# A one-core decoder layer in split fp32: seven small edits between the first and the last norm

## The diff under test

The page numbers are read in four groups between the first weight loads, not in one block. The tables of the mixing are loaded by SyncE's queue (GpSimd issued them before), and the masking waits for the spatial weights alone. GpSimd, not ScalarE, casts the high part of weight unit 1, and ScalarE takes every third of the first norm's 16 evictions instead of every second. GpSimd scales the residual behind the low parts of the second MLP group, not ahead of them. The last norm's first halves of streams 0 and 1 are turned within the last product's first half. Stream 3 is normalised by TensorE: it multiplies `res` by a diagonal of the gain (built by GpSimd in `w_raw`), adds the rank-two term of (-mean, std) by (gain, bias) and ScalarE scales the sum by 1/std. One score product and one cast of ScalarE also move in their queues. Hunks that only allocate tiles or semaphores, or adapt a count, are left out below.

```diff
@@ -349,7 +356,7 @@
             bank = (s_bank[0], s_bank[1], t_bank, o_bank)[q % 4]
-            return hf, k, bank[:, 0:WIDE[hf]], q % 2 == 1
+            return hf, k, bank[:, 0:WIDE[hf]], q % 3 == 2
 
...
@@ -388,7 +395,7 @@
 
-        TURNS = [(0, 0), (0, 1), (1, 0), (1, 1), (2, 0), (2, 1), (3, 0), (4, 0), (3, 1), (4, 1)]
+        TURNS = [(0, 0), (1, 0), (0, 1), (1, 1), (2, 0), (2, 1), (3, 0), (4, 0), (3, 1), (4, 1)]
 
...
@@ -495,13 +502,16 @@
             sp.dma_start(ptab[:, :], page_table.rearrange("(a b) p -> a (b p)", a=1)).then_inc(pages_loaded, 16)
+            pages = []
             for u in range(STAGE, 8):
                 load_first(u)
+                if u == 3:
+                    sp.wait_ge(pages_loaded, 16)
+                if u in (3, 4, 5, 6):
+                    pages += [sp.value_load(ptab[0:1, n:n + 1], min_val=0, max_val=n_pool - 1)
+                              for n in range(4 * (u - 3), 4 * (u - 2))]
             sp.dma_start(s_cst[:, :], s_consts[:, S_ROWS:]).then_inc(s_const_loaded, 16)
             sp.dma_start(s_rows[:, :], s_consts[:, 0:S_ROWS]).then_inc(s_const_loaded, 16)
-            sp.wait_ge(pages_loaded, 16)
-            pages = [sp.value_load(ptab[0:1, n:n + 1], min_val=0, max_val=n_pool - 1)
-                     for n in range(NB * PAGES)]
             for n in range(2):
...
@@ -538,6 +548,16 @@
                 load_keys(n)
+            sp.wait_ge(m_ready, 6)
+            sp.wait_ge(kv_out[0], 16 * 6)
+            sp.wait_ge(kv_out[1], 16 * 6)
+            sp.dma_start(wsp[:, :, :], w_spatial).then_inc(wsp_loaded, 16)
+            for j, row in enumerate((lnc_g, lnc_b)):
+                sp.dma_start(lnc[:, j, :], row.to_broadcast([P, W_C])).then_inc(g_loaded, 16)
+            for g in range(GROUPS):
+                j, g2 = divmod(g, 2)
+                sp.dma_start(bsp[HD * g2:HD * (g2 + 1), j, :],
+                             b_spatial[g:g + 1, :].to_broadcast([HD, CHUNK])).then_inc(g_loaded, 16)
             sp.wait_ge(lo_done, IN_UNITS + RING)
...
@@ -562,6 +582,8 @@
             for j, row in enumerate((ln2_g, ln2_b)):
+                sp.dma_start(gb[j:j + 1, :], row).then_inc(gb_loaded, 16)
+            for j, row in enumerate((ln2_g, ln2_b)):
                 sp.dma_start(ln2[:, j, :], row.to_broadcast([P, D_MODEL])).then_inc(ln2_loaded, 16)
...
@@ -572,11 +594,11 @@
                 store(n // 2, (1, 0)[n % 2], y_pool_done, n + 1)
-            store(3, 0, y_dve_done, 1)
-            store(3, 1, y_dve_done, 2)
+            store(3, 0, y_act_done, 1)
+            store(4, 0, y_dve_done, 1)
+            store(3, 1, y_act_done, 2)
             store(2, 0, y_pool_done, 6)
-            store(4, 0, y_dve_done, 3)
-            store(4, 1, y_dve_done, 4)
+            store(4, 1, y_dve_done, 2)
 
...
@@ -587,7 +609,7 @@
             def lo_part(slot, stage, u):
-                pool.wait_ge(hi_done, u)
+                pool.wait_ge(hi_done, u - 1)
                 for a in range(0, KT * P, 2 * P):
...
@@ -605,7 +627,13 @@
                                    ALU.subtract).then_inc(w0_lo if a < 3 else lo_done, 1)
-            lo_part(1, 1, 1)
+            pool.wait_ge(w_loaded[1], 16)
+            pool.tensor_copy(w_hi[:, 1, :], w_raw[:, 1, :]).then_inc(w1_hi, 1)
+            pool.wait_ge(w1_hi, 1)
+            for a in range(4):
+                part = slice(2 * P * a, 2 * P * (a + 1))
+                pool.tensor_tensor(w_lo[:, 1, part], w_raw[:, 1, part], w_hi[:, 1, part].bitcast(F32),
+                                   ALU.subtract).then_inc(w1_lo if a < 3 else lo_done, 1)
             lo_part(2, 2 % STAGE, 2)
...
@@ -635,28 +663,18 @@
 
-            pool.wait_ge(m_ready, 6)
-            pool.wait_ge(kv_out[0], 16 * 6)
-            pool.wait_ge(kv_out[1], 16 * 6)
-            for j, row in enumerate((lnc_g, lnc_b)):
-                pool.dma_start(lnc[:, j, :], row.to_broadcast([P, W_C])).then_inc(g_loaded, 16)
-            pool.dma_start(wsp[:, :, :], w_spatial).then_inc(g_loaded, 16)
-            for g in range(GROUPS):
-                j, g2 = divmod(g, 2)
-                pool.dma_start(bsp[HD * g2:HD * (g2 + 1), j, :],
-                               b_spatial[g:g + 1, :].to_broadcast([HD, CHUNK])).then_inc(g_loaded, 16)
             pool.wait_ge(wbd_zero, 1)
                                w_spatial[0:NQ, :, 0:NQ]).then_inc(wbd_loaded, 16)
-            pool.wait_ge(g_loaded, 16 * (3 + GROUPS))
+            pool.wait_ge(wsp_loaded, 16)
             for g in range(GROUPS):
             for u in range(IN_UNITS + RING, FF0):
-                pool.wait_ge(hi_done, u)
+                pool.wait_ge(hi_done, u - 1)
                 pool.tensor_tensor(wo_lo[:, u - IN_UNITS - RING, :], w_raw[:, u % STAGE, :],
...
@@ -665,22 +683,24 @@
                                    ALU.subtract).then_inc(centred_pool, 1)
-            pool.wait_ge(norm1_lo, 2 * KT)
-            for k in range(KT):
-                pool.tensor_scalar(res[:, k, :], res[:, k, :], lnp[:, 3, k:k + 1], ALPHA, ALU.add,
-                                   ALU.mult).then_inc(res_scaled, 1)
-
-            first = [True]
-
             def segment(kind, par, prev, c):
-                if first[0]:
-                    first[0] = False
+                if prev is None:
                     return
                     lo_part((FF0 + j) % RING, (FF0 + j) % STAGE, c["unit"] + j)
+                if c["unit"] == FF0 + FG:
+                    pool.wait_ge(norm1_lo, 2 * KT)
+                    for k in range(KT):
+                        pool.tensor_scalar(res[:, k, :], res[:, k, :], lnp[:, 3, k:k + 1], ALPHA, ALU.add,
+                                           ALU.mult).then_inc(res_scaled, 1)
             mlp(pool, segment)
             pool.wait_ge(ln2_loaded, 32)
+            pool.wait_ge(lo_done, UNITS)
+            for k in range(KT):
+                cols = slice(P * k, P * (k + 1))
+                pool.tensor_tensor(w_raw[:, 0, cols], ln2[:, 0, cols], c_("ident"), ALU.mult).then_inc(diag_ready, 1)
+
             for n in range(6):
...
@@ -721,16 +741,21 @@
 
-            def x_high(q):
+            def x_own(q):
 
                                    scale=lnp[:, 0, k:k + 1]).then_inc(xn_act, 1)
-                    act.wait_ge(xn_act, q // 2 + 1)
+
+            def x_high(q):
+
+                hf, k, bank, own = x_step(q)
+                if own:
+                    act.wait_ge(xn_act, q // 3 + 1)
                 else:
-                    act.wait_ge(xn_dve, q // 2 + 1)
+                    act.wait_ge(xn_dve, q - (q + 1) // 3 + 1)
                 act.activation(h_hi[:, k, halves(hf)], x_n[:, k, halves(hf)], ACT.Copy).then_inc(x_hi, 1)
...
@@ -742,13 +767,14 @@
             for q in range(2 * KT):
+                if q + 1 < 2 * KT:
+                    x_own(q + 1)
                 x_high(q)
                     x_normal(3, slice(0, D_MODEL))
-                if q == 3:
+                if q == 2:
                     x_std_step(4)
-                    hi_part(1, 1, 1, None, 16)
-                if q == 5:
+                if q == 4:
                     x_normal(4, slice(0, D_MODEL))
...
@@ -872,10 +898,12 @@
                         hi_unit(RING + 2)
-                    if n == 1 or i and s == 0:
+                    if i and s == 0:
                         stack_q_hi(i, 1)
                         read_half(3 * (i + 1) + (1, 3, 6).index(s))
+                    if n == 1:
+                        stack_q_hi(i, 1)
                     if s in (2, 5, 7):
...
@@ -1052,13 +1080,21 @@
                 act.wait_ge(y_aggregated, o + 1)
-                act.activation(y_sd[0:r, o:o + 1], y_mv[0:r, o, 1:2], ACT.Sqrt, bias=eps[0:r, 0:1]).then_inc(y_std, 1)
+                act.activation(y_sd[0:r, o:o + 1] if o != 3 else y_pair[:, 1:2], y_mv[0:r, o, 1:2], ACT.Sqrt,
+                               bias=eps[0:r, 0:1]).then_inc(y_std, 1)
                 if o >= 3:
                                    bias=y_sh[0:r, o:o + 1], scale=y_rs[0:r, o:o + 1]).then_inc(y_copied, 1)
+            act.wait_ge(y_rows_turned, 1)
+            act.activation(y_rows[:, :], acc[0:2, 0, 0:P], ACT.Copy).then_inc(y_rows_copied, 1)
+            act.wait_ge(y_rec, 7)
+            for j in range(2):
+                act.wait_ge(y_gained, j + 1)
+                act.activation(y_n[:, 3, 512 * j:512 * (j + 1)], acc[:, 2 + j, :], ACT.Copy,
+                               scale=y_rs[:, 3:4]).then_inc(y_act_done, 1)
 
...
@@ -1114,13 +1150,14 @@
             x_scale(3)
+            x_value(1)
             for q in range(2 * KT):
-                if q + 1 < 2 * KT:
-                    x_value(q + 1)
                 x_rest(q)
-                if q in (1, 2):
-                    x_stats(4, q - 1)
-                if q == 4:
+                if q + 2 < 2 * KT:
+                    x_value(q + 2)
+                if q in (0, 1):
+                    x_stats(4, q)
+                if q == 3:
                     x_scale(4)
...
```

(102 more changed lines are left out.)

## The program it belongs to

```python
def layer_norm(x, g, b):
    mu = x.mean(-1, keepdims=True); var = square(x - mu).mean(-1, keepdims=True)
    return (x - mu) * rsqrt(var + 1e-5) * g + b

h = layer_norm(x, ln_in_g, ln_in_b)
qa, ka, va, qb, kb, vb, uc, vc = split(h @ w_in)            # 22 units of 128 columns
o_a = moba_attention(qa, cat(pages_ka, ka), cat(pages_va, va))        # 6 heads x 64
o_b = stick_breaking_attention(qb, cat(pages_kb, kb), cat(pages_vb, vb))   # 6 x 64
vc  = layer_norm(gelu(vc), ln_c_g, ln_c_b)                  # 4 groups x 64
o_c = gelu(uc) * (tril(w_spatial) @ vc + b_spatial)         # chunks of 128
h = layer_norm(alpha * h + cat(o_a, o_b, o_c) @ w_out, ln1_g, ln1_b)
f = square(relu(h @ w_ff1)) @ w_ff2
y = layer_norm(alpha * h + f, ln2_g, ln2_b)                 # also returned: new k, v and vc rows
```

## The kernel as it stood

| What | Value |
| --- | --- |
| median of three runs | 716.58 us (715.93 to 717.15) |
| profiled execution, its time / its span | 715.25 us / 713.4 us |
| busy: TensorE / VectorE / ScalarE / GpSimd | 683.6 / 371.9 / 271.0 / 347.8 us |
| TensorE busy in 0 to 30 us | 24.26 of 30 us |
| TensorE busy in 45 to 70 us | 22.54 of 25 us |
| TensorE busy in 205 to 262 us | 51.96 of 57 us |
| TensorE busy in 305 to 335 us | 25.62 of 30 us |
| TensorE busy in 335 to 686 us | 351.00 of 351 us |
| TensorE busy in 686 to 714 us | 15.54 of 28 us |

### Its profile

The page is one execution under the profiler, slowest core; times in us unless marked ns, Lnnn a source line. Parts: engine busy times, 40 slices in busy tenths (PEclk is TensorE's granted clock), DMA queues, the critical chain, the costliest instruction groups (busy, mean ns, idle before and its releaser), DMA issues.

```text
span 713.4 us, 13784 instructions
## 1 busy us (share of the span) xinstructions
PE 683.6 (96%) x5602; PEld 658.2 (92%) x5602; DVE 371.9 (52%) x698; ACT 271.0 (38%) x515; POOL 347.8 (49%) x440
## 2 busy tenths in 40 slices
PE   7899999999999799989999999999999999999993
PEld 5898999999998489988999999999999999999992
DVE  6645656476654645779633533424425435235247
ACT  5875666777656224641312212212222122122112
POOL 3544333444445324437864544545545555455417
PEclk9999999999999999999999999999999999999997
DMA  6343322321458913201332222222222222222303
GB/s 217 116 135 119 106 75 62 99 59 64 136 169 272 333 44 118 61 31 35 114 119 89 89 89 90 89 90 89 89 89 81 97 71 85 97 77 90 116 1 125
DMA packets 32976, 73.64 MB, mean 103 GB/s; under 512 B 3666, under 2 KB 18546, under 8 KB 32914
## 3 DMA queue, kind: packets, MB, share of 16 engines
q1 hardware_dynamic: 25778, 68.73, 29.5%
q10 hardware_dynamic: 6576, 3.38, 1.7%
q0 software_dynamic: 560, 0.66, 0.4%
HBM read 67.15 MB, written 5.60 MB: 102 GB/s over the span
## 4 chain that ended last, share of the span: by engine, by line
PE 83%; DVE 4%; POOL 4%; DMA 2%; issue 2%; ACT 2%; SPq 2%; DVEq 0%; ACTq 0%; POOLq 0%
PE acc L1577 73%; POOL w_lo L593 2%; PE o_bank L1683 2%; SPq L503 1%; DMA bsp<-b_spatial 1%; POOL res L670 1%; PE t_bank L1669 1%; DMA xin<-x_prompt 1%; PE acc L1669 1%; POOL wsp L654 1%; DMA w_raw<-weights 1%; PE acc L1699 1%; PE s_bank L1659 1%; ACT xin L721 1%; DVE y_n L1461 1%
## 5 line engine op out<-in xcount | busy, mean ns | idle before, releaser
L593 POOL TENSOR_TENSOR w_lo<-w_raw,w_hi 128x256 fp32r<-128x256 f32 x356 | 284.5, 830 | 292.7 <-ACT w_hi L700 292.7
L1577 PE MATMUL acc<-h_hi,w_hi 128*128 128x256 f32 (+1 forms) x864 | 258.9, 300 | 4.8 <-DVE h_lo L1103 1.2
L1577 PE MATMUL acc<-h_lo,w_hi 128*128 128x256 f32 (+1 forms) x864 | 249.7, 289 | 0.0
L1577 PE MATMUL acc<-h_hi,w_lo 128*128 128x256 f32 (+1 forms) x864 | 249.4, 289 | 0.0
L700 ACT ACTIVATE w_hi<-w_raw 128x1024 fp32r<-128x1024 f32 x89 | 94.2, 1060 | 243.1 <-PE acc L1577 214.0
L1577 PEld LDWEIGHTS acc<-h_hi,w_hi 128*128 128x128 f32 x864 | 163.7, 190 | 8.7 <-issue 3.3
L1577 PE MATMUL acc<-m_hi,w_lo 128*128 128x256 f32 (+1 forms) x576 | 166.4, 289 | 0.0
L1577 PE MATMUL acc<-m_lo,w_hi 128*128 128x256 f32 (+1 forms) x576 | 166.4, 289 | 0.0
L1577 PE MATMUL acc<-m_hi,w_hi 128*128 128x256 f32 (+1 forms) x576 | 166.2, 288 | 0.0
L1577 PEld LDWEIGHTS acc<-h_lo,w_hi 128*128 128x128 f32 x864 | 163.6, 189 | 0.4
L1577 PEld LDWEIGHTS acc<-h_hi,w_lo 128*128 128x128 f32 x864 | 162.7, 188 | 0.0
(11 more groups left out here) (249 smaller groups left out, 803.6 us busy)
## 6 DMA issues: line engine op xcount, KB each, us to landing
w_raw<-weights SPq DMA_DIRECT2D x94, 512.0 KB, 3.5
k_t<-cache_k_a SPq DMA_DIRECT2D x16, 192.0 KB, 3.3
k_t<-cache_k_b SPq DMA_DIRECT2D x16, 192.0 KB, 5.4
xin<-x_prompt SPq DMA_DIRECT2D x4, 512.0 KB, 5.9
y_prompt<-y_n SPq DMA_DIRECT2D x8, 256.0 KB, 2.0
v_pg<-cache_v_a SPq DMA_DIRECT2D x8, 192.0 KB, 4.0
v_pg<-cache_v_b SPq DMA_DIRECT2D x8, 192.0 KB, 6.5
k_t<-cache_v_b SPq DMA_DIRECT2D x8, 192.0 KB, 6.6
```

The lines of the kernel that those rows point to most:

```text
L593: op = pool.tensor_tensor(w_lo[:, slot, part], w_raw[:, stage, part], w_hi[:, slot, part].bitcast(F32), ALU.subtract)
L1577: mm = pe.matmul(out, w[:, slot, cols(k)], x[:, ks[k], halves(hf)], start=(fresh and k == 0 and pas == 0), stop=last)
```

## Measured

Change in run time: -1.5%.

The changed kernel takes 706.77 us (median of four runs, 704.64 to 707.28) against 716.87 us before (four runs, 715.93 to 724.27, one more than in the table ahead): ratio 0.9847, 95% interval 0.9813 to 0.9882. The profiled execution took 707.28 us, the longest of the four; the one that the rows of before come from took 715.25 us. The two traces therefore account for 8.0 us of span (713.4 to 705.4), and the medians for 10.1 us.

A forecast was written before the change was run, and what follows sets the result against it. TensorE was taken to bound the kernel, busy for 683.6 of 713.4 us. The terms 0.8 + 1.4 + 2.0 + 1.2 + 1.6 + 0.4 = 7.4 us took 716.6 to 709.2 us, between 705.5 and 713.0 in 8 of 10 cases.

The forecast's parts named there:

- The end: Last norm: VectorE's serial passes for tiles 3 and 4 end the kernel; dividing them and turning first halves sooner gives 2.0 us.
- stream 3 on TensorE: Last norm: VectorE could end about 2.9 us sooner, but tile 3's own chain ends last or nearly so; 1.6 us taken.
- the earlier turns: Last norm: first halves turned sooner give 0.4 us.
- The start: Kernel start: taking unit 1's cast and some evictions from ScalarE gives about 0.8 of TensorE's 2.9 us wait for normalised input.
- The page numbers: Before the next head pair: spread reads let the weights behind them start earlier; 1.4 us of a 1.7 us stall.
- The mixing tables: Mixing: own semaphore and SyncE's queue remove TensorE's wait for the masked table, whose masking waited for other tables; 2.0 us.
- The residual: Low part TensorE waits for: GpSimd's 6.64 us scaling stands ahead of it; putting it behind gives 1.2 us.
- only idle places can give time back: Whole kernel: TensorE is busy for 683.6 of 713.4 us, so gains come only where it idles.
- The strongest counter-case: Slower kernel, about 720 us: cast costs about 3.45 us, sample values come 4 us later, tail gives nothing; slower by over 0.2%: 0.06.

## Looking back

### Why the prediction was right, and where its sizes were off

The main cause of the gain of 10.1 us (716.87 to 706.77 us, ratio 0.9847 with an interval of 0.9813 to 0.9882) is that TensorE, which was busy for 96% of the span before, stands idle for less time: 29.8 us of the span before (713.4 - 683.6) and 17.1 us after (705.4 - 688.3), though stream 3 of the last norm gives it more to do. Between the two traces 8.0 us of span went: 2.1 us up to the first 256-column product, 2.0 us at the second head pair, 0.8 us around the mixing, 1.4 us at the first MLP group and 3.2 us at the end, less 1.5 us that came back at the output projection and the first norm. The prediction named these places, forecast 7.4 us and 709.2 us, and the time lies in its range of 705.5 to 713.0. That its sum came so near the traces' 8.0 us is partly luck: the start and the end gave 2.5 us more than it said, the mixing gave 1.2 us less, and 1.5 us came back where it saw nothing.

**The end was put at 2.0 us (1.6 for stream 3 on TensorE, 0.4 for the earlier turns) and measured 3.2 us.** The direction and the reason were right: the end was VectorE's serial chain. With stream 3 alone put back on VectorE, the time from the start of the last 24 product matmuls to the end of the span grew by about 2.1 us. The prediction reckoned that VectorE could end 2.9 us sooner and took 1.3 us off for TensorE's own chain, fearing that it would end last. Against that kernel VectorE did end 2.8 us sooner (9.98 against 12.74 us behind the same matmul); TensorE's chain, with ScalarE's passes, was done at 701.62 us, ahead of VectorE's 702.30 us, and about 0.6 us were lost in the stores behind them. The other 1.1 us of the 3.2 us weren't isolated; the earlier turns are part of them.

**The start was put at 0.8 us and measured 2.1 to 2.3 us: the term that was mis-sized most.** It was priced as TensorE's idle time alone. The trace of before has a wait of 1.22 us for the last input tile, and behind it TensorE ran at the lower of its two clocks (1.2 and 2.4 GHz) from 21.77 to 25.18 us. Its mean granted clock from the first product to the first 256-column product was 0.89, and 1.00 in the changed kernel.

```profile
14.25:29.51 15.26, 12.81 (x78) 11.02 (x77) 10.95 (x23) 13.01 (x24) 9.15 (x12) 0.89 0.29 84
21.77:25.18 3.41, 3.25 (x14) 3.22 (x15) 2.14 (x4) 3.24 (x8) 1.39 (x3) 0.50 0.53 154
```

```profile
14.49:27.44 12.95, 11.64 (x78) 9.59 (x77) 11.56 (x24) 10.09 (x20) 10.56 (x13) 1.00 0.24 82
```

(Columns: stretch, its length, busy time of TensorE, its weight load, VectorE, ScalarE and GpSimd, granted clock, DMA share, GB/s; before first, then after.) The rows split the 2.3 us: for the same 78 records TensorE was busy 1.2 us less (12.81 to 11.64 us) and idle 1.1 us less. That the busy half is the clock is borne out by the kernel with the evictions split one in two again: it has the same wait, 1.20 us, but a clock of 1.00, and from the turn of the last input tile to the first 256-column product it took 6.17 us, where the kernel before took 7.58 us without an idle moment.

Neither part of the change is the cause by itself: with the cast of unit 1 back on ScalarE the stretch took 13.25 us, with the evictions split one in two again 12.73 us, both near the 12.95 us of the changed kernel and far from the 15.26 us of before, and the clock from 14 to 27 us was 1.00 in both. That the two parts stand in for one another is the reading that fits; the kernel with both undone and all else kept was not run. Each kernel has one trace, so whether the lower clock came in every execution of the kernel before, or in some executions of the one with the evictions split again (705.20 to 711.28 us, the traced one the shortest), stays open.

**The page numbers were put at 1.4 us and measured 0.9 to 1.5 us.** With the reads put back in one block, the stretch from the first 256-column product to the second head pair took 40.41 us, against 38.92 us in the changed kernel and 38.94 to 39.47 us in five others that keep the reads spread. The chain is as forecast in kind: SyncE reads 16 numbers for 9.7 us, the next weights are issued 9.3 us later, and ScalarE, whose order has a cast of these weights ahead of the keys that TensorE needs, waits for them 3.12 us. TensorE's wait for the keys came back at 0.90 us; before it was 1.70 us. The rest of this stretch's 1.98 us wasn't isolated.

**The mixing tables were put at 2.0 us; the trace shows 0.8 us, and about 2 us at an equal clock.** The wait for the masked table did go, but TensorE still waits in the same place, 2.3 us, now for VectorE's normalised rows. The gain is that the mixing starts sooner, and that the wait of 1.9 us for sample values ahead of it went as well. The clock took part of it back: the stretch with the mixing took 24.61 us at a granted clock of 0.86. Kernels with the same work there took 22.61 us at 1.00 (with another wait of 0.99 us for a page of keys in it), 23.11 and 23.42 us at 0.93 and 25.72 us at 0.80 (a fifth, 25.46 us at 0.93, had 2.4 us of that wait and is left out), and the kernel before 25.98 us at 0.93. At 0.93 the change is thus worth 2.6 to 2.9 us in this stretch, less 0.54 us for the score product that now runs in the stretch ahead: 2.0 to 2.3 us. With the tables alone back on GpSimd the stretch took 24.88 us at 0.93, so their queue is worth 1.5 to 1.8 us of that. The prediction's reason, that the masking waited for the load of other tables, holds for the trace of before (2.45 us of GpSimd's time); with the tables back on GpSimd that wait did not return. There GpSimd's own issuing of 15 loads, 8.5 us against 4.7 us for the 8 that the change leaves it, held the masking back.

**The residual was put at 1.2 us and measured 1.0 us** with the scaling alone put back (1.4 us between the two traces). GpSimd had room behind the low parts: it scales for 8.14 us there, and no wait of TensorE follows.

**What the prediction left out is 1.5 us that came back.** The output projection takes 0.70 us longer, 0.4 us of it a new wait for a low part of GpSimd. The first norm takes 0.79 us longer, and not by waiting: TensorE's wait for the sums of squares grew to 2.23 us (1.87 us before), but others shrank, and its idle time in the stretch fell from 2.7 to 2.5 us. Its busy time for the same work rose from 14.84 to 15.87 us, at a mean granted clock of 0.91 (1.00 before). All six kernels with one part of the change undone show 0.91 there too. The prediction held that only idle places can give time back; the start and this stretch changed by the clock as well.

The remaining 2 us between the 8.0 us of the traces and the 10.1 us of the medians belong to executions that left no rows. The changed kernel's four had mean granted clocks of 0.991 to 0.998 and spans of 705.4 to 702.4 us, the shortest at the highest clock, and the traced one was the longest. That points to the clock; it isn't shown. The median of before rests on four runs, one of them 724.27 us; in two later sets of 12 and 11 runs the same kernel took 715.86 and 716.13 us, by which the gain would be nearer 9 us.

The strongest counter-case, that GpSimd's cast of unit 1 holds TensorE back, the tables on SyncE's queue delay the sample values and the end gives nothing (about 720 us), failed at each of its steps: the cast took 1.33 us and TensorE waited for no low part of that unit, the wait for the sample values went instead of growing, and the end gained.

### What to carry to other kernels

In a kernel whose busiest engine is over 95% busy, look for the few places where it waits and ask what stands ahead of the awaited work in the releaser's own queue: here 9.7 us of number reads ahead of a weight load, 6.6 us of scaling ahead of a low part, and the issuing of 15 small loads ahead of a mask. When one wait is removed, find out which wait is next in the same place before counting its full length, and compare stretches at an equal granted clock, since a stretch with the same work ran from 22.6 to 25.7 us as the clock granted to it fell from 1.00 to 0.80. A serial end on one engine was worth dividing here, about 2.1 us, although the other engines' chain ended only 0.7 us ahead of VectorE's.

### What the runs showed of the hardware

GpSimd's masking of four 128x128 tables took 4.91 us before. Its first two masks ran beside VectorE's two operations `vt<-vt,lnc`, each with two 128x1280 inputs, and took 1.76 and 1.70 us; the last two started when these were over and took 0.90 and 0.66 us. In the changed kernel the masking ran earlier, in part beside a reduction of VectorE with a single input, and took 1.70 us, 0.46 to 0.47 us a mask. Before first, then after:

```profile
235.01 4.91 POOL L654 TENSOR_TENSOR wsp<-wsp,cst 128x128 f32<-128x128 f32 x4 [2.45 <-DMA bsp<-b_spatial]
```

```profile
226.58 1.70 POOL L672 TENSOR_TENSOR wsp<-wsp,cst 128x128 f32<-128x128 f32 x4
230.12 3.91 POOL L675 TENSOR_TENSOR wbd<-wbd,s_cst 32x32 f32<-32x32 f32 x4 [1.84 <-DMA wbd<-w_spatial]
```

```profile
227.07 1.49 DVE L1320 TENSOR_REDUCE v_s<-vsq 128x20 f32<-128x1280 f32 x1 [0.81 <-ACT vsq L936]
...
230.84 3.10 DVE L1364 TENSOR_TENSOR vt<-vt,lnc 128x1280 f32<-128x1280 f32 x2
```

The small masks of 32x32, which took 0.88 us before, when VectorE's pair was over, took 3.91 us here: two that started behind an operation of the pair took 1.49 and 1.56 us, one that started just ahead of it 0.24 us. VectorE's pair, 3.10 us here and 3.16 us before, was hardly longer than two of its like multiplications `vt<-vt,v_s`, which took 1.49 us each before, without a mask beside them. The Trainium skill, "GPSIMD Engine Reference", section "1. Specifications", says that GpSimd shares its interfaces to the on-chip memory with VectorE and contends with VectorE instructions that read two inputs there. These rows agree: a 128x128 mask took 0.46 us beside the reduction and 1.7 us beside an operation with two inputs.

At the end of the kernel it is VectorE that loses. In the changed kernel the second pass of its last finishing pair, `y_n<-y_n,y_rs,ln`, took 1.75 us, beside a multiplication of GpSimd (1.59 us) that had started 0.40 us ahead of it; with stream 3 back on VectorE the same pass ran when GpSimd was done and took 0.74 us. In these rows the engine whose operation started first kept its time, and the other one paid. The pair of 2.87 us by which the prediction priced the end also ran beside GpSimd; the pair behind it, of the same shape and without GpSimd, took 1.40 us.

TensorE's granted clock fell to the lower level behind some waits and not behind others of the same length: the wait of 2.25 us for `vt` stands in the changed kernel (0.86 in its stretch) and in the kernel with the evictions split one in two (1.00). The Trainium skill, "TensorE: Matmul & The Clock Gate", section "Part 1: The HAM clock gate", says that the clock follows how busy TensorE has been and that the lower level is the default. The rows agree that it fell only near waits or at the end, when TensorE had little or nothing left to do; which of the waits it falls behind, no run here shows.
